# One 16 KB gather for each expert pick, four shared places, and the adds placed anew

## The chip, the core and the metric

The kernel runs on one core of a Trainium2 chip. The core has a matrix engine (TensorE, PE in the profile), a vector engine (VectorE, DVE), a scalar engine (ScalarE, ACT), GpSimd (POOL), a sync engine (SP) that mostly issues loads, and 16 DMA engines that move data between HBM and the on-chip memory. The metric is the device time of one execution, in microseconds (us).

## What is computed

Two transformer blocks run one after the other over 256 tokens of width 2048, all in float32. The part that matters here is the second half of the first block, a layer of 16384 small experts. For each token 8 heads pick 16 experts each, so 128 experts for a token, and each expert is one row of 2048 numbers in a "down" table and one in an "up" table:

```python
u = expert_down[ib]                       # rows of 2048, 128 for a token
act = jax.nn.gelu(jnp.einsum('td,thkd->thk', xb, u), approximate=False)
vv = expert_up[ib]
return jnp.einsum('thk,thkd->td', gb * act, vv)
```

So each pick costs a dot product with its down row, a gelu, a product with the gate `gb`, and an add of the weighed up row. Nothing is shared between tokens: the rows must be fetched for each of them, 256 x 128 x 2 rows of 8 KB, 537 MB.

## The kernel before

Tokens lie on the 128 partitions, in two tiles of 128 tokens (t = 0 and 1). A "pick" n (0 to 255) is one of the 128 expert choices of tile n // 128, for all of its 128 tokens at once. Every engine has its program written out by hand. For the picks they all run over the same list of ticks n = 0, 1, 2, ..., and between two ticks each engine does "beside" work from a table (`steps_beside_picks`): the first block's projections for tile 1, and the beginning of the second block for tile 0. Each engine works strictly in the order in which its program is written, and semaphores tie the engines together. The weights of the beside work come in units of 1 MB, which SP loads into four half-slots of the tile `W`, as PE uses up the units that lay there before.

For each pick, before the change:

- POOL gathers the down row (line 918, 1 MB: 128 rows of 8 KB) into one of three places (`down_row`, in the slots `W[:, 2]` and `W[:, 3]`). For that it waits until pick n - 3 has had its dot product (`dotted`). Then it gathers the up row (line 927, 1 MB) into one of three places (for n < 12) or four (`up_row`, in `W[:, 3]`, `XS`, and the half of `XT` that is free), once the pick that lay there has been added (`added` by PE, `added_dve` by VectorE).
- VectorE multiplies the down row with the tile's activations and sums (line 2838). This is the dot product, and it overwrites the row.
- ScalarE takes the gelu (line 2018), multiplies by the gate (line 2020), and for a pick of PE scales an identity matrix into a diagonal one (line 2026).
- Three picks of four are added by PE: four products of the diagonal matrix with the up row, 512 columns each, summed in PSUM (line 1579). Every fourth (n % 4 == 3) is added by VectorE straight into `H` (`add_weighed`, line 2587), and in VectorE's program this stands behind the dot product of the next pick. The very last pick, 255, is added in four pieces in `keep_sum` (line 2608).

At the end SP loads the first two units of the second block's tile 1 (`WHOLE_AGAIN`, 2 MB each) when the down row and the up row of pick 255 have landed, and the rest when all picks are dotted and added.

Of the kernel before, what the change touches and what calls it, by code (L numbers as in the profile page):

```python
# [34 lines left out]


DOWN_ROWS = 3
# [79 lines left out]

UP_ROWS = rows_of_up()
# [14 lines left out]
BY_DVE = [n for n in range(PICKS) if n % 4 == 3]  # L133
BY_PE = [n for n in range(PICKS) if n % 4 != 3]
# [259 lines left out]
def two_blocks(nc, A, consts, gains, turned_x, turned_keys, units_of_8, units_of_4, experts, out):  # L394
# [7 lines left out]
    with ctx:  # L402
# [8 lines left out]
        XT = sb("XT", [P, T2, D])  # L411
# [173 lines left out]
        down_in = [sem(f"down_in{b}") for b in range(DOWN_ROWS)]  # L585
        up_in = [sem(f"up_in{b}") for b in range(5)]
# [81 lines left out]

        def down_row(n):

            b = n % DOWN_ROWS
            return W[:, 2 + b // 2, (b % 2) * D:(b % 2 + 1) * D]

        def up_row(n):

            b = UP_ROWS[n][0]
            return (W[:, 3, D:2 * D], XS[:, 0, :], XS[:, 1, :], XT[:, 0, :], XT[:, 1, :])[b]

# [76 lines left out]
        def _(sp):  # L755
# [133 lines left out]
        def _(pool):  # L889
# [12 lines left out]
            down_t, up_t = A["peer_expert_down"][0], A["peer_expert_up"][0]  # L902
            pool.wait_ge(w_used, INDEX["query", 0, 0, 0] + 1)
            pool.wait_ge(merged, 4)
            for n in range(PICKS):
                if n == 0:
                    pool.wait_ge(idx_ready, 1)
                elif n == 2:
                    pool.wait_ge(w_used, INDEX["query", 0, 0, 1] + 1)
                elif n == 8:  # L910
                    pool.wait_ge(idx_ready, 2)
                elif n in STARTS:
                    pool.wait_ge(idx_ready, STARTS.index(n) + 2)
                row = bass.IndirectOffsetOnAxis(idx_all[:, n // P, n % P:n % P + 1], 0)
                if n >= DOWN_ROWS:
                    pool.wait_ge(dotted, n - DOWN_ROWS + 1)
                pool.sem_inc(gathers, 1)
                pool.indirect_dma_start(down_row(n), None, down_t, row).then_inc(down_in[n % DOWN_ROWS], 16)  # L918
                b, earlier, _ = UP_ROWS[n]
                if earlier in BY_DVE:  # L920
                    pool.wait_ge(added_dve, DVE_COUNT[earlier] + 1)
                elif earlier is not None:
                    pool.wait_ge(added, PE_COUNT[earlier] + 1)
                elif b >= 3:
                    pool.wait_ge(w_used, INDEX[("query", 1, 15) if b == 4 else ("query", 0, 3, 3)] + 1)
                pool.sem_inc(gathers, 1)
                pool.indirect_dma_start(up_row(n), None, up_t, row).then_inc(up_in[b], 16)  # L927
# [36 lines left out]
        def _(pe):  # L964
# [604 lines left out]
            for n in range(TICKS):  # L1569
# [3 lines left out]
                if n in BY_PE:  # L1573
                    m = PE_COUNT[n]
                    b, _, count = UP_ROWS[n]
                    pe.wait_ge(up_in[b], 16 * count)
# [599 lines left out]
        def _(dve):  # L2176
# [403 lines left out]
            def add_weighed(n):  # L2580

                b, _, count = UP_ROWS[n]
                h, j = H[:, n // P, :], n % TOPK
                dve.wait_ge(weight_ready, DVE_COUNT[n] + 1)
                dve.wait_ge(up_in[b], 16 * count)
# [3 lines left out]
            def keep_sum(t):  # L2589
# [11 lines left out]
                b, _, count = UP_ROWS[n]  # L2601
                dve.wait_ge(weight_ready, DVE_COUNT[n] + 1)
                dve.wait_ge(up_in[b], 16 * count)
# [225 lines left out]
            for n in range(TICKS):  # L2829
                if n < PICKS:  # L2830
# [4 lines left out]
                    dve.wait_ge(down_in[n % DOWN_ROWS], 16 * (n // DOWN_ROWS + 1))  # L2835
# [5 lines left out]
                    if n - 1 in BY_DVE:  # L2841
                        add_weighed(n - 1)
# [286 lines left out]
def by_pair(inputs):  # L3129
# [11 lines left out]
          "w_peer_query", "peer_sub_keys", "peer_expert_down", "peer_expert_up", "final_norm", "p_2",  # L3141
# [30 lines left out]
```

## Time and profile before

| | |
|---|---|
| median of 3 runs | 3183.75 us (3183.43 to 3183.8) |
| the profiled execution | 3185.79 us, of which its span is 3184.0 us |
| PE busy | 2911.4 us (91% of the span) |
| VectorE busy | 1243.7 us (39%) |
| DMA | 1206.67 MB, mean 379 GB/s |
| first and last gather issued | 503.2 and 2318.6 us |

The span is what the profile shows of the execution: all times "at x us" are counted from its start. The granted clock (PEclk) is the share of TensorE's full clock that it was given. A DMA share of 1.00 means that all 16 DMA engines had a packet in work all the time; the packets' times overlap a little, so the share goes slightly over 1. The stage of the picks takes 1815 us of the span, well over half of it. In the rows below, a group's idle time is that of the engine just before its instructions, with what ended it.

### The profile page before, as it was taken

The page shows a single profiled execution, that of the slowest core. Times are in us where ns is not written, and L with a number is a line of the kernel's source. Part 1 is how long each engine was busy: PE and PEld are TensorE (multiplying, and loading weights), DVE is VectorE, ACT ScalarE, POOL GpSimd, SP SyncE. Part 2 cuts the span into 40 slices and gives each one's busy share as a digit, 9 for nine tenths or more (in the row PEclk, how much of TensorE's full clock was granted, in tenths as well). Part 3 has the DMA queues.
Part 4 walks back from the last instruction along what each step waited for, and adds up shares of the span by engine and source line. Part 5 has one row for each costly group of instructions (what it writes and reads, how often), then busy time and mean ns, then how long its engine had stood idle before and what let it go on. Part 6 is the DMA issues. An engine that isn't in the chain of part 4 may idle for free.

```text
span 3184.0 us, 24031 instructions
## 1 busy us (share of the span) xinstructions
PE 2911.4 (91%) x8008; PEld 1288.6 (40%) x8008; DVE 1243.7 (39%) x1942; ACT 553.7 (17%) x1318; POOL 710.3 (22%) x657
## 2 busy tenths in 40 slices
PE   8999999899989989898687788887889999999999
PEld 3444444344444434344243333333344543333344
DVE  0201004535454443444865755644542232322220
ACT  1111001112121110111323211221222121000010
POOL 0000002323324222233544433333500010110000
PEclk9999999899999999999888988898899999999999
DMA  9877888999999999999999999999987689999972
GB/s 375 319 282 284 302 348 327 410 419 416 421 421 415 421 421 422 421 421 420 405 407 409 421 422 422 422 421 421 412 342 272 228 345 427 430 433 430 433 313 79
DMA packets 133331, 1206.67 MB, mean 379 GB/s; under 512 B 14784, under 2 KB 17392, under 8 KB 19312
## 3 DMA queue, kind: packets, MB, share of 16 engines
q1 hardware_dynamic: 59168, 668.03, 51.9%
q0 software_dynamic: 74064, 537.41, 41.0%
q8 instruction: 51, 0.84, 0.1%
q14 instruction: 48, 0.39, 0.0%
HBM read 1203.28 MB, written 2.10 MB: 379 GB/s over the span
## 4 chain that ended last, share of the span: by engine, by line
PE 50%; DMA 37%; DVE 5%; issue 4%; DVEq 2%; ACT 2%; POOL 1%; ACTq 0%; SPq 0%; POOLq 0%
DMA W<-in_peer_expert_down,big 27%; PE bank L1002 14%; DMA W<-experts 7%; PE bank L1579 7%; PE bank L992 6%; PE bank L1181 5%; PE bank L1672 5%; PE bank L1741 3%; PE bank L1069 3%; DVE W L2838 2%; PE bank L1655 2%; DVEq L2586 1%; PE bank L1695 1%; DMA W<-units_of 1%; DMA XT<-in_peer_expert_up,big 1%
## 5 line engine op out<-in xcount | busy, mean ns | idle before, releaser
L2838 DVE CUSTOM_DVE_ANT_0 W<-W,big 128x2048 f32<-128x2048 f32 x256 | 586.2, 2290 | 712.1 <-DMA W<-in_peer_expert_down,big 711.2
L918 POOL DMA_INDIRECT W<-in_peer_expert_down,big x256 | 339.9, 1328 | 1132.9 <-DVE small L2838 564.6
L1579 PE MATMUL bank<-XS,big 128*128 128x512 f32 x1024 | 477.3, 613 | 44.3 <-ACT big L2026 35.7
L1579 PE MATMUL bank<-XT,big 128*128 128x512 f32 x488 | 294.3, 759 | 179.3 <-ACT big L2026 160.2
L1579 PEld LDWEIGHTS bank<-XS,big 128*128 128x128 f32 x1024 | 197.8, 196 | 303.7 <-issue 283.9
L1002 PE MATMUL bank<-W,XT 128*128 128x512 f32 x672 | 294.4, 596 | 0.0
L2018 ACT ACTIVATE small<-small 128x1 f32<-128x1 f32 x256 | 51.9, 203 | 1227.9 <-DVE small L2838 1217.7
L1579 PEld LDWEIGHTS bank<-XT,big 128*128 128x128 f32 x488 | 116.5, 248 | 346.2 <-issue 243.2
L927 POOL DMA_INDIRECT XS<-in_peer_expert_up,big x130 | 160.7, 1236 | 310.4 <-PE bank L1579 240.5
L1672 PE MATMUL bank<-W,XS 128*64 128x512 f32 x1024 | 224.7, 593 | 2.7 <-DMA W<-experts 2.7
L992 PE MATMUL bank<-W,XT 128*128 128x512 f32 x480 | 210.8, 596 | 9.7 <-DMA W<-units_of 8.3
L1181 PE MATMUL bank<-W,XT 128*128 128x512 f32 x464 | 204.3, 593 | 3.0 <-ACT big L1827 1.7
L1002 PE MATMUL bank<-W,big 128*128 128x512 f32 x448 | 194.7, 593 | 1.7 <-ACT big L1809 1.0
L1002 PEld LDWEIGHTS bank<-W,XT 128*128 128x128 f32 x672 | 127.5, 191 | 154.0 <-issue 153.8
L1069 PE MATMUL bank<-W,XT 128*128 128x512 f32 x384 | 168.3, 592 | 1.9 <-ACT big L2061 1.9
L2587 DVE SCALAR_TENSOR_TENSOR H<-W,small,H 128x2048 f32<-128x2048 f32 x61 | 143.4, 2351 | 5.7
L1424 PE MATMUL bank<-W,XT 128*128 128x512 f32 x320 | 144.0, 593 | 0.0
L1069 PE MATMUL bank<-W,big 128*128 128x512 f32 x320 | 140.1, 592 | 0.0
L992 PEld LDWEIGHTS bank<-W,XT 128*128 128x128 f32 x480 | 91.0, 191 | 120.0 <-issue 109.2
L1672 PEld LDWEIGHTS bank<-W,XS 128*64 128x64 f32 x1024 | 72.5, 137 | 151.8 <-issue 139.4
L1181 PEld LDWEIGHTS bank<-W,XT 128*128 128x128 f32 x464 | 87.0, 190 | 109.0 <-issue 105.9
L1655 PE MATMUL bank<-big 128*128 128x512 f32 x272 | 130.6, 611 | 0.0
(410 smaller groups left out, 2405.2 us busy)
## 6 DMA issues: line engine op xcount, KB each, us to landing
W<-units_of SPq DMA_DIRECT2D x102, 2048.0 KB, 8.2
W<-experts SPq DMA_DIRECT2D x34, 4096.0 KB, 19.5
W<-units_of SPq DMA_DIRECT2D x128, 1024.0 KB, 9.8
big<-experts SPq DMA_DIRECT2D x16, 4096.0 KB, 16.6
W<-in_w_in SPq DMA_DIRECT2D x32, 1024.0 KB, 12.0
W<-in_w_ret_branch SPq DMA_DIRECT2D x16, 1024.0 KB, 12.5
W<-in_w_out SPq DMA_DIRECT2D x16, 1024.0 KB, 12.6
W<-in_w_peer_query SPq DMA_DIRECT2D x16, 1024.0 KB, 11.6
```

The source lines that it names most:

```text
L918: pool.indirect_dma_start(down_row(n), None, down_t, row).then_inc(down_in[n % DOWN_ROWS], 16)
L927: pool.indirect_dma_start(up_row(n), None, up_t, row).then_inc(up_in[b], 16)
L992: mm = pe.matmul(bank[q % 4][:, :], xt(8 * half + k, 0), slot(u)[:, k, :], start=half == 0 and k == 0, stop=half == 1 and k == 7)
L1002: mm = pe.matmul(out, lhs(k), slot(i)[:, k, :], start=first and k == 0, stop=last and k == ks - 1)
L1069: mm = pe.matmul(bank[4 + c][:, :], lhs, slot(i, D)[:, 0, c * CH:(c + 1) * CH], start=first, stop=last)
L1181: mm = pe.matmul(bank[4 + c][:, :], xt(ks * j + k, 1), slot(i, width)[:, k, c * CH:(c + 1) * CH], start=j == 0 and k == 0, stop=ks * j + k ...
L1424: mm = pe.matmul(bank[c][:, :], lhs(k), slot(i, 1024)[:, k, c * CH:(c + 1) * CH], start=first and k == 0, stop=last and k == 1)
L1579: mm = pe.matmul(bank[4 * (n // P) + c][:, :], DIAG[:, m % 4, :], up_row(n)[:, c * CH:(c + 1) * CH], start=n % P == 0, stop=n % P == P - 2)
L1655: pe.matmul(bank[t][:, :], SELT[:, buf, t * P:(t + 1) * P], YS[:, n * CH:(n + 1) * CH], start=True, stop=True).then_inc(scat_mm, 1)
L1672: mm = pe.matmul(bank[2][lo:hi, :], XTE[:, p, 8 * half + k, lo:hi], moving(half, e, k), start=half == 0 and k == 0, stop=half == 1 and k == 7)
L2587: STT(h, up_row(n), wts[:, j:j + 1], h, ALU.mult, ALU.add).then_inc(added_dve, 1)
L2838: dve.tensor_tensor_reduce(out=down_row(n), in0=down_row(n), in1=HN[n // P], scale=1.0, scalar=0.0, op0=ALU.mult, op1=ALU.add, accum_out=d ...
```

## The change

The two tables are joined on the host, the down row and the up row of an expert side by side, into one table `tables` with rows of 16 KB. One gather fetches both for a pick. It goes to one of four shared places of 16 KB (three while n < 12): `W[:, 2]`, `W[:, 3]`, the whole of `XS`, and a new row of 8 KB that lies between the two halves of `XT` and is used together with whichever half is free. A place becomes free when its pick is added, for the down half too; the wait on `dotted` is gone. The picks that VectorE adds are now added right behind their own dot product, and of the last twenty only pick 255 is VectorE's, so four picks (239, 243, 247 and 251) go to PE. The space for the new row comes from building the program with `dynamic_dma_scratch_size=8192`, which was left at its default before.

```diff
-def rows_of_up():
+def rows_of_picks():
     rows, seen = [], {}
     for n in range(PICKS):
-        spare = [3] if 12 <= n < P else [4] if n >= P else []
-        ring = [1, 2, 0] + spare
+        ring = [0, 1, 2, 3] if n >= 12 else [0, 1, 2]
...
-BY_DVE = [n for n in range(PICKS) if n % 4 == 3]
-BY_PE = [n for n in range(PICKS) if n % 4 != 3]
+BY_DVE = [n for n in range(PICKS) if n % 4 == 3 and (n < PICKS - 20 or n == PICKS - 1)]
+BY_PE = [n for n in range(PICKS) if n not in BY_DVE]
...
+        def both_rows(n):
+
+            b = ROWS[n][0]
+            if b < 3:
+                return XSf if b == 2 else W[:, 2 + b, :]
+            return xt_and_row[:, n // P:n // P + 2, :].rearrange("p t n -> p (t n)")
+
         def down_row(n):
-            b = n % DOWN_ROWS
-            return W[:, 2 + b // 2, (b % 2) * D:(b % 2 + 1) * D]
+            return both_rows(n)[:, 0:D]
...
-            sp.wait_ge(down_in[(PICKS - 1) % DOWN_ROWS], 16 * ((PICKS - 1) // DOWN_ROWS + 1))
+            sp.wait_ge(row_in[ROWS[PICKS - 1][0]], 16 * ROWS[PICKS - 1][2])
             load(WHOLE_AGAIN)
-            sp.wait_ge(up_in[UP_ROWS[PICKS - 1][0]], 16 * UP_ROWS[PICKS - 1][2])
             load(WHOLE_AGAIN + 1)
...
-                if n >= DOWN_ROWS:
-                    pool.wait_ge(dotted, n - DOWN_ROWS + 1)
-                pool.sem_inc(gathers, 1)
-                pool.indirect_dma_start(down_row(n), None, down_t, row).then_inc(down_in[n % DOWN_ROWS], 16)
-                b, earlier, _ = UP_ROWS[n]
+                b, earlier, _ = ROWS[n]
+                if b == 3 and earlier in range(P) and n >= P:
+                    pool.wait_ge(w_used, INDEX["query", 1, 15] + 1)
                 if earlier in BY_DVE:
                     pool.wait_ge(added_dve, DVE_COUNT[earlier] + 1)
                 elif earlier is not None:
                     pool.wait_ge(added, PE_COUNT[earlier] + 1)
...
-                pool.indirect_dma_start(up_row(n), None, up_t, row).then_inc(up_in[b], 16)
+                pool.indirect_dma_start(both_rows(n), None, A["tables"], row).then_inc(row_in[b], 16)
...
-                    if n - 1 in BY_DVE:
-                        add_weighed(n - 1)
+                    if n in BY_DVE and n < PICKS - 1:
+                        add_weighed(n)
...
-    nc = bacc.Bacc("TRN2", target_bir_lowering=False, num_devices=1)
+    nc = bacc.Bacc("TRN2", target_bir_lowering=False, num_devices=1, dynamic_dma_scratch_size=8192)
...
+    laid["tables"] = np.concatenate([np.asarray(inputs[name], np.float32)[0] for name in ("peer_expert_down", "peer_expert_up")], 1)
```

Three places in the order of the instructions show it. POOL's gathers in the middle of the picks, first before, then after (`dotted`, `added` and `added_dve` are the semaphores it waits on):

```order
L918 DMA W<-in_peer_expert_down,big 128x2048 [waits dotted]
L927 DMA W<-in_peer_expert_up,big 128x2048 [waits added_dve]
L918 DMA W<-in_peer_expert_down,big 128x2048 [waits dotted]
L927 DMA XT<-in_peer_expert_up,big 128x2048 [waits added]
L918 DMA W<-in_peer_expert_down,big 128x2048 [waits dotted]
L927 DMA XS<-in_peer_expert_up,big 128x2048 [waits added]
```

```order
28 L924 DMA xt_and_row<-tables,big 128x4096 [waits idx_ready,added]
29 L924 DMA W<-tables,big 128x4096 [waits added] x2
30 L924 DMA XS<-tables,big 128x4096 [waits added_dve]
31 L924 DMA xt_and_row<-tables,big 128x4096 [waits added]
32 L924 DMA W<-tables,big 128x4096 [waits added] x2
```

Two gathers of a pick have become one, twice as wide, that waits for an add alone. VectorE in the second half of the picks, before and then after ("ISA" of line 2838, or 2835 after, is the dot product, with a short read of its sum behind it; SCALAR_TENSOR_TENSOR is the add):

```order
992 L2838 ISA W,small<-W,big 128x2048 [waits diag_ready,down_in0]
993 L2838 ISA small 128x1
994 L2838 ISA W,small<-W,big 128x2048 [waits diag_ready,down_in1]
995 L2838 ISA small 128x1
996 L2838 ISA W,small<-W,big 128x2048 [waits diag_ready,down_in2]
997 L2838 ISA small 128x1
998 L2838 ISA W,small<-W,big 128x2048 [waits diag_ready,down_in0]
999 L2838 ISA small 128x1
1000 L2587 SCALAR_TENSOR_TENSOR H<-W,small,H 128x2048 [waits up_in0,weight_ready]
```

```order
992 L2835 ISA W,small<-W,big 128x2048 [waits diag_ready,row_in0]
993 L2835 ISA small 128x1
994 L2835 ISA W,small<-W,big 128x2048 [waits diag_ready,row_in1]
995 L2835 ISA small 128x1
996 L2835 ISA XS,small<-XS,big 128x2048 [waits diag_ready,row_in2]
997 L2835 ISA small 128x1
998 L2584 SCALAR_TENSOR_TENSOR H<-XS,small,H 128x2048 [waits row_in2,weight_ready]
```

The add has moved ahead of the next pick's dot product, so it waits for `weight_ready` (ScalarE) of the dot product just before it. PE at the last picks, after the change (`bank4` to `bank7` hold the sum):

```order
1906 L1576 MATMUL bank4<-W,big 128x512 [waits diag_ready,row_in1]
1907 L1576 MATMUL bank5<-W,big 128x512
1908 L1576 MATMUL bank6<-W,big 128x512
1909 L1576 MATMUL bank7<-W,big 128x512
1910 L1576 MATMUL bank4<-XS,big 128x512 [waits diag_ready,row_in2]
1911 L1576 MATMUL bank5<-XS,big 128x512
1912 L1576 MATMUL bank6<-XS,big 128x512
1913 L1576 MATMUL bank7<-XS,big 128x512
1914 L1576 MATMUL bank4<-xt_and_row,big 128x512 [waits diag_ready,row_in3]
```

The four products from `XS`, pick 251, are new on PE; before, VectorE added this pick between the dot products of picks 252 and 253.

## Rows read from the trace of the kernel before

**Rows 1.** The page: busy time and share, and GB/s of 40 slices.
```profile
PE 2911.4 (91%) x8008; PEld 1288.6 (40%) x8008; DVE 1243.7 (39%) x1942; ACT 553.7 (17%) x1318; POOL 710.3 (22%) x657
GB/s 375 319 282 284 302 348 327 410 419 416 421 421 415 421 421 422 421 421 420 405 407 409 421 422 422 422 421 421 412 342 272 228 345 427 430 433 430 433 313 79
```
**Rows 2.** Windows of 50 us: busy us (instructions) of each engine, clock, DMA.
```profile
core 0: us, PE busy (x) PEld busy (x) DVE busy (x) ACT busy (x) POOL busy (x), PEclk, DMA share, GB/s
750.00:800.00 50.00, 50.00 (x133) 23.27 (x132) 25.97 (x48) 11.73 (x31) 14.90 (x11) 1.00 1.01 422
...
1550.00:1600.00 50.00, 35.16 (x78) 14.95 (x77) 45.27 (x80) 19.06 (x40) 24.02 (x17) 0.88 1.00 398
...
1950.00:2000.00 50.00, 39.92 (x88) 17.26 (x88) 32.98 (x65) 10.22 (x26) 18.06 (x16) 0.90 1.01 422
...
2300.00:2350.00 50.00, 41.64 (x116) 20.54 (x117) 26.50 (x32) 11.75 (x24) 10.68 (x8) 0.87 0.98 382
```
**Rows 3.** DMA view of 1800 to 2250 us, gathers and loads in 8 KB packets.
```profile
DMA packets 26036, 189.63 MB, mean 421 GB/s; under 512 B 2896, under 2 KB 2896, under 8 KB 2896
```
**Rows 4.** DMA view of 35 to 65 us, mostly loads of 2 MB.
```profile
DMA packets 917, 12.84 MB, mean 428 GB/s; under 512 B 108, under 2 KB 108, under 8 KB 108
...
W<-units_of SPq DMA_DIRECT2D x4, 2048.0 KB, 15.3
```
**Rows 5.** DMA view of 2650 to 2900 us, loads of 4 MB alone.
```profile
DMA packets 3712, 108.00 MB, mean 432 GB/s; under 512 B 416, under 2 KB 416, under 8 KB 416
```
**Rows 6.** DMA views from 650, 900, 1500, 1800 us: queues; issues, us to landing.
```profile
q0 software_dynamic: 7665, 55.78, 53.8%
q1 hardware_dynamic: 6730, 48.97, 47.1%
...
W<-in_peer_expert_down,big POOLq DMA_INDIRECT x28, 21.7
...
W<-in_peer_expert_down,big POOLq DMA_INDIRECT x71, 21.5
...
W<-in_peer_expert_down,big POOLq DMA_INDIRECT x51, 13.0
...
W<-in_peer_expert_down,big POOLq DMA_INDIRECT x80, 15.5
```
**Rows 7.** Line 918 alone: its instructions' ns min/median/max, and its DMAs.
```profile
L918 POOL DMA_INDIRECT W<-in_peer_expert_down,big x256: 934/940/3042, 503.2 to 2316.4; - x128
...
DMA to landing us min/median/max: 5.7/15.5/26.7
```
**Rows 8.** Chain of waits, shares by line, 650 to 900, then 1800 to 2290.
```profile
by line: PE bank L1181 51.0%; PE bank L1579 24.0%; DMA W<-in_peer_expert_down,big 19.3%; DMA W<-units_of 6.3%; PE bank L1304 1.4%; DVEq L2474 1.0%; issue 0.9%; DVE W L2838 0.9%; PE bank L1202 0.8%; PE bank L1271 0.7%; PE bank L1270 0.7%; PE
...
by line: DMA W<-in_peer_expert_down,big 71.9%; issue 8.4%; PE bank L1579 6.4%; DVEq L2586 4.1%; DVE W L2838 3.8%; PE bank L1424 2.1%; DVEq L2464 0.7%; DVE H L2587 0.5%; ACT big L2026 0.3%; POOL XS L927 0.3%; POOL W L927 0.3%; POOL W L918 0.
```
**Rows 9.** Waits of the run and of 500 to 650 us: us, times, longest.
```profile
DVE W L2838 <- DMA W<-in_peer_expert_down,big: 711.2, 194, 7.7
...
POOL XS L927 <- PE bank L1579: 39.0, 5, 17.8
```
**Rows 10.** Timeline at picks 247 and 248: start, us, instruction, idle before.
```profile
2284.48 2.29 DVE L2838 CUSTOM_DVE_ANT_0 W<-W,big 128x2048 f32<-128x2048 f32 x1 [0.73 <-DMA W<-in_peer_expert_down,big]
...
2287.09 0.29 ACT L2020 ACTIVATE small<-small,big 128x1 f32<-128x1 f32 x1
...
2289.44 2.29 DVE L2838 CUSTOM_DVE_ANT_0 W<-W,big 128x2048 f32<-128x2048 f32 x1 [2.58 <-DMA W<-in_peer_expert_down,big]
...
2291.83 2.35 DVE L2587 SCALAR_TENSOR_TENSOR H<-W,small,H 128x2048 f32<-128x2048 f32 x1
...
2292.95 3.67 PE L1579 MATMUL bank<-XT,big 128*128 128x512 f32 x8 [2.57 <-ACT big L2026]
```
**Rows 11.** Chain of waits at the last pick: start, us, what.
```profile
2316.36 9.40 DMA W<-in_peer_expert_down,big
2325.79 2.29 DVE W L2838
```

More of the change, by code:

```diff
@@ L34 @@
 W2_F, W2_RX, W2_RG = 3072, 3080, 4104
-DOWN_ROWS = 3
 def order_of_units():
@@ L115, in rows_of_up @@
     return rows
-UP_ROWS = rows_of_up()
+ROWS = rows_of_picks()
 GROUPS = [(0, 0, 1), (0, 1, 1)] + [(g // 4, 2 * (g % 4), 2) for g in range(1, 8)]
@@ L410, in two_blocks @@
         H = sb("H", [P, T2, D])
-        XT = sb("XT", [P, T2, D])
+        xt_and_row = sb("xt_and_row", [P, 1 + T2, D])
+        XT = xt_and_row[:, 0:3:2, :]
         XS = sb("XS", [P, T2, D])
@@ L584, in two_blocks @@
             sem(n) for n in ("best_ready", "gate_exp", "idx_ready", "gate_ready"))
-        down_in = [sem(f"down_in{b}") for b in range(DOWN_ROWS)]
-        up_in = [sem(f"up_in{b}") for b in range(5)]
+        row_in = [sem(f"row_in{b}") for b in range(4)]
         gathers = sem("gathers")
@@ L907, in _ @@
                     pool.wait_ge(idx_ready, 1)
-                elif n == 2:
+                elif n == 1:
                     pool.wait_ge(w_used, INDEX["query", 0, 0, 1] + 1)
@@ L923, in _ @@
                     pool.wait_ge(added, PE_COUNT[earlier] + 1)
-                elif b >= 3:
-                    pool.wait_ge(w_used, INDEX[("query", 1, 15) if b == 4 else ("query", 0, 3, 3)] + 1)
+                elif b == 3:
+                    pool.wait_ge(w_used, INDEX["query", 0, 3, 3] + 1)
                 pool.sem_inc(gathers, 1)
-                pool.indirect_dma_start(up_row(n), None, up_t, row).then_inc(up_in[b], 16)
+                pool.indirect_dma_start(both_rows(n), None, A["tables"], row).then_inc(row_in[b], 16)
             pool.wait_ge(peer_done, 1)
@@ L1574, in _ @@
                     m = PE_COUNT[n]
-                    b, _, count = UP_ROWS[n]
-                    pe.wait_ge(up_in[b], 16 * count)
+                    b, _, count = ROWS[n]
+                    pe.wait_ge(row_in[b], 16 * count)
                     pe.wait_ge(diag_ready, m + 1)
@@ L2580, in add_weighed @@
             def add_weighed(n):
-                b, _, count = UP_ROWS[n]
+                b, _, count = ROWS[n]
                 h, j = H[:, n // P, :], n % TOPK
                 dve.wait_ge(weight_ready, DVE_COUNT[n] + 1)
-                dve.wait_ge(up_in[b], 16 * count)
+                dve.wait_ge(row_in[b], 16 * count)
                 dve.drain()
@@ L2600, in keep_sum @@
                 n = PICKS - 1
-                b, _, count = UP_ROWS[n]
+                b, _, count = ROWS[n]
                 dve.wait_ge(weight_ready, DVE_COUNT[n] + 1)
-                dve.wait_ge(up_in[b], 16 * count)
+                dve.wait_ge(row_in[b], 16 * count)
                 dve.drain()
@@ L2834, in _ @@
                         coming, steps = choose(5), 2
-                    dve.wait_ge(down_in[n % DOWN_ROWS], 16 * (n // DOWN_ROWS + 1))
+                    dve.wait_ge(row_in[ROWS[n][0]], 16 * ROWS[n][2])
                     if n >= BATCH:
```

6 lines of the change are left out of this document (2 added, 4 removed).

## The prediction

> **What bounds the kernel now.** I read the GB/s of the 40 slices first [rows 1]: from the eighth slice on, for some 1600 us, it stands near 421 GB/s, where the slices before it go up and down with PE's needs. Then the windows [rows 2]: in the stage of the picks the DMA share is 1.00 or 1.01 even where PE is idle a fifth of the time (39.92 of 50 us at 1950). So the 16 DMA engines are the limit there, and not a wait for any one transfer. The chain of waits agrees for the late part, where the landing of the down row is 71.9% of the chain, but not for 650 to 900 us, where two lines of PE make up 75% of it [rows 8] and PE is busy for all of 50 us at 750 [rows 2]. There PE and DMA are both full. VectorE is no bound on the whole: its dot products stood 711.2 us waiting for down rows [rows 9]. Only around 1550 us is it nearly full (45.27 of 50 us) [rows 2].
>
> So the question is what a byte of a gather costs the DMA engines, and whether they still always have one to fetch.
>
> **The rate.** In 8 KB packets the stage moves 189.63 MB in 450 us, 421.4 GB/s [rows 3]; a pick of 2 x 1 MiB (2.097 MB) takes 4.98 us of all engines. Larger packets went faster in the same trace: 428 GB/s with loads that are mostly 2 MB, 16 KB for a partition [rows 4], and 432 GB/s with 4 MB, 32 KB for a partition [rows 5]. At 428 a pick takes 4.90 us: 0.08 us less. The two ends give the same: let a pick cost a time V for its bytes and f for each packet (256 packets of 8 KB on 16 engines, so 16 on each). Then V + 16 f = 4.98, and with 32 KB packets (4 on each) V + 4 f = 2.097 / 432 = 4.85; so f = 0.010, and with 8 packets V + 8 f = 4.90 (an estimate from these rows). Bounds: nothing, if random rows don't gain what sequential loads do, and 0.12 us, the full step to 432. I take 0.08, since [rows 4] has packets of just this size.
>
> It counts where DMA alone is the limit. From 900 to 2290 us there are 71 + 51 + 80 = 202 picks [rows 6]: 202 x 0.08 = **16 us less**. For the 28 picks of 650 to 900 [rows 6] I take nothing, as PE is full there (with them, 2.2 us more).
>
> **The places.** A gather of 2 MB now waits for an add alone. What keeps the DMA engines busy is that gathers wait in their queue: from issue to landing took 13.0 us in the median in 1500 to 1800 and 15.5 in 1800 to 2290 [rows 6], where the quickest took 5.7 [rows 7]; the rest is queueing. What remains of that? For a pick of PE the time from dot product to end of the add is 2296.62 - 2289.44 = 7.2 us (dot 2.29, the two small steps and the diagonal of ScalarE, then 3.67 on PE) [rows 10]. Add 0.94 us for the gather's instruction [rows 7] and about 0.6 for semaphores: 8.7 us from landing to reissue. The quickest landing of a gather of 2 MB would be 5.7 + 2.5 = 8.2 us (an estimate: another 1 MB at 421 GB/s). Round trip 16.9 us. Four places give a place back every 4 x 490 / 80 = 24.5 us in 1800 to 2290, and 4 x 300 / 51 = 23.5 us in 1500 to 1800, so 7 us remain before the queue runs dry. That is enough in the mean, not in every burst. Before, the dot product began one gather (2.5 us) ahead of the up row's landing, and this head start is lost to PE's picks. VectorE's picks win instead: the add of pick 247 ran from 2291.83 to 2294.18, behind the next dot product, where its weight was ready at 2287.38 [rows 10]; right behind its own dot product it would end at 2289.7, 4.4 us earlier, at every fourth place. I charge **2.5 us** for bursts that now reach the bottom of the queue (bounds: 0 and 20, see the first rival).
>
> **VectorE's own wait.** At each of its 59 adds VectorE stands from the end of the dot product (2286.78 with its read) to the weight (2287.38) [rows 10], 0.6 us plus a semaphore: some 0.75 us, 44 us in all. Queued behind it are the dot products of the next picks and VectorE's beside work, for which ScalarE and PE wait. The cover is the 711.2 us for which it waits for rows anyway [rows 9]; without it all 44 would count. It is thin only near 1550 us; two or three adds lie there: **1 us**, at most 4.
>
> **The four adds that go to PE** are 4 x 3.67 = 14.7 us of PE [rows 10] in the last twenty picks, some 110 us in which PE is busy about 40 of 50 us [rows 2]. Hidden, and VectorE loses 4 x 2.35 us; if PE were full, it would cost 14.7. I take nothing.
>
> **The ends.** At the last pick the down row landed ahead of its up row, and the chain goes down row, dot product (2325.79), ScalarE, last adds [rows 11]. One row of 16 KB lands as a whole, when the up row would have: one more MB at 421 GB/s, **2.5 us later** (bounds 0 and 5). SP's two loads of the next stage wait for the same landing and shift by the same 2.5 us, beside the chain of the last adds and not behind it. At the start, with three places, POOL already waits for PE's adds, 39.0 us in five waits with one of 17.8 [rows 9]; a down row can no longer be fetched ahead of that. PE has the weights' products beside it: **1 us**, bounds 0 and 6.
>
> **At no cost:** 256 fewer gathers are as many fewer instructions of 0.94 us on POOL, which is busy 22% [rows 1, 7]. The smaller scratch: if POOL were held up at every gather as at its slowest (3.04 us), that would be 256 x 2.1 us more on POOL, less than the gathers it loses give back with its idle time [rows 1, 7]; nothing. The longer waits on POOL hold nothing but gathers.
>
> **Sum:** -16 + 2.5 + 1 + 2.5 + 1 = -9 us. The profiled execution has a span of 3184.0 us in 3185.79; the median of the runs is 3183.75. A difference made in the span shifts all three alike: 3183.75 - 9 = **3175 us**.
>
> **Rivals.** *The queue runs dry, slower.* The place is the bound wherever an add comes more than 7 us late, behind PE's beside work or a full VectorE. Already before, the rate sank in such stretches: 398 GB/s at 1550 and 382 at 2300 [rows 2], 405 to 409 in three slices [rows 1], so some 10 us are lost in them against 421. Against it speaks that no stretch lost more with nearly the same room (7 MB of places before, 8 now). If the loss grew threefold, to 30 us, the sum is -16 + 20 + 4.5 = +8: **3192 us**.
>
> *PE takes over.* If PE's full stretches up to 1500 us hand nothing on, only the 131 picks behind count: -10.5 + 7 = -3.5, **3180 us**. For it: the chain of 650 to 900 [rows 8]. Against: PE is not full in the mean (91% [rows 1]).
>
> *The packet's size does nothing for gathers* (the change doesn't do what it says): 0 + 4 to 7, **3189 us**. For it: no row shows a gather with other packets. Against: gathers and loads at 8 KB run at one rate, whichever has more of the queue.
>
> *Loads are crowded out.* While both queues were full, they shared nearly evenly, 53.8% and 47.1% [rows 6], gathers and loads both in 8 KB packets. With packets of 16 KB against 8 the gathers could get two thirds, and 1 MB of weights would take 7.5 us instead of 5.0 while both wait. Since the four places then fill and the gathers stop, the bytes are the same in sum; if PE stood for an eighth of that, 0.3 us at each of some 50 picks, 15 us are lost: **3190 us**. (The Trainium skill, DMA: Bandwidth & Descriptors, section Queues, rings and completion order, says that an engine takes turns between the queues by whole packets; by that rule this rival would hold in full, and the even shares above agree with it.)
>
> *More than forecast:* the earlier release of VectorE's places also fills the dips, and the gathers reach 432: 230 x 0.12 = 28 us less, 5 given back: **3161 us**.
>
> **How the numbers follow.** What a measurement of this kernel can tell from no change is about 0.2%, 6.4 us: faster is below 3177.4, slower above 3190.1. The forecast (3168 to 3180) has 0.42, of which 0.36 is below 3177.4; more than forecast 0.13; PE takes over 0.18 (0.03 faster); size does nothing 0.10 (0.03 slower); loads crowded out 0.05 (0.02 slower); the dry queue 0.12. Faster: 0.36 + 0.13 + 0.03 = 0.52. Slower: 0.12 + 0.03 + 0.02 and the forecast's bad tail 0.01 = 0.18. Same: 0.30. The range goes from 3160 (more than forecast included) to 3192, the dry queue's own time, beyond which half of that rival and little else lies.
>
> **What the profile of the changed kernel would show.** The rate: 427 to 429 GB/s instead of 421 in windows of 1800 to 2250; at 421 the first term is wrong. The places: a DMA share of 1.00 there; windows under 0.97 mean a dry queue. VectorE: its adds idle some 0.7 us each, waiting for ScalarE. The end: the last dot product 2 to 3 us later behind the last gather's issue than now. The loads: issue to landing of 1 MB weights well above today's. I would be wrong altogether if PE turned out to be busy 50 of 50 us throughout, or if POOL's gather instructions grew to several us.

## The result, and the profile after

The changed kernel took 3204.61 us in the median of 4 runs (3200.94 to 3205.61), beside 3183.59 us (3182.91 to 3183.8) for the kernel before: a ratio of 1.0062, interval 1.005 to 1.0074. It is slower by 21 us, where 9 us less were forecast, and above the range's upper end of 3192. The profiled execution took 3205.07 us with a span of 3203.3, 19.3 us more than before.

The page of the kernel after, its busy times and GB/s of 40 slices:

```profile
PE 2920.9 (91%) x8040; PEld 1290.0 (40%) x8040; DVE 1234.0 (39%) x1938; ACT 555.1 (17%) x1322; POOL 398.1 (12%) x401
...
DMA  9877897999999999999999999999987689999972
GB/s 372 316 282 289 299 350 315 391 417 424 425 425 397 425 413 411 422 402 426 399 397 409 410 427 427 426 426 424 416 321 268 230 337 429 431 432 431 432 314 79
DMA packets 96464, 1206.63 MB, mean 377 GB/s; under 512 B 10688, under 2 KB 13296, under 8 KB 15216
```

Beside [rows 1]: where the slices of the picks are good they are better than before, 424 to 427 instead of 421. But six slices between them fell, to 397, 413, 411, 402, 399 and 397, where the kernel before had 415, 421, 422, 421, 405 and 407. The bytes are the same, so the question is when the DMA engines stood. Two windows of the kernel before that [rows 2] does not have, then windows of the kernel after (columns as in [rows 2]):

```profile
600.00:650.00 50.00, 43.69 (x101) 19.79 (x102) 26.25 (x54) 7.10 (x21) 17.38 (x13) 0.90 0.97 398
950.00:1000.00 50.00, 41.02 (x98) 18.82 (x99) 29.17 (x24) 9.35 (x29) 24.40 (x16) 0.86 1.00 411
```

```profile
600.00:650.00 50.00, 41.62 (x101) 19.26 (x100) 28.33 (x56) 5.65 (x18) 11.80 (x7) 0.90 0.89 363
950.00:1000.00 50.00, 34.17 (x80) 15.47 (x81) 31.83 (x31) 11.65 (x31) 11.48 (x8) 0.83 0.93 387
1550.00:1600.00 50.00, 34.34 (x75) 15.23 (x76) 39.77 (x68) 14.21 (x34) 15.81 (x8) 0.81 0.95 390
1600.00:1650.00 50.00, 46.66 (x116) 22.28 (x115) 36.48 (x70) 17.24 (x35) 12.99 (x9) 0.86 0.94 378
1700.00:1750.00 50.00, 40.20 (x103) 18.26 (x102) 31.86 (x52) 12.99 (x35) 10.03 (x8) 0.93 0.95 398
1950.00:2000.00 50.00, 39.57 (x82) 16.65 (x81) 28.79 (x51) 6.39 (x22) 7.51 (x8) 0.88 1.01 426
2300.00:2350.00 50.00, 39.74 (x124) 19.55 (x124) 27.43 (x33) 12.73 (x36) 8.08 (x7) 0.97 0.92 376
```

The last two columns say it: at 1950 the share is 1.01 and the rate 426, 4 GB/s up on [rows 2], a little less than forecast. At 600, 950, 1550 to 1650, 1700 and 2300 the share is 0.89 to 0.95; in the same windows of the kernel before it was 0.97 to 1.00. In the part that is missing the DMA engines had nothing to fetch. The wait that keeps a gather from being issued is POOL's:

```profile
POOL W L924 <- PE bank L1576: 707.9, 115, 25.6
...
POOL xt_and_row L924 <- PE bank L1576: 537.3, 50, 20.9
...
DVE W L2835 <- DMA W<-tables,big: 409.4, 99, 10.4
...
DVE H L2584 <- ACT small L2017: 73.8, 59, 12.2
```

POOL's waits are no loss in themselves, as long as earlier gathers still lie in the queue. Three places of the timeline show where none did. The first is the start of the picks (start, us, engine, line, what, idle before):

```profile
504.76 1.03 POOL L924 DMA_INDIRECT W<-tables,big  x1 [430.96 <-DVE big L2538]
506.98 0.99 POOL L924 DMA_INDIRECT W<-tables,big  x1 [1.19 <-PE bank L1107]
508.28 0.94 POOL L924 DMA_INDIRECT XS<-tables,big  x1 [0.30 <-issue]
514.97 2.29 DVE L2835 CUSTOM_DVE_ANT_0 W<-W,big 128x2048 f32<-128x2048 f32 x1 [2.41 <-DMA W<-tables,big]
...
528.78 5.22 PE L1576 MATMUL bank<-W,big 128*128 128x512 f32 x8 [3.22 <-ACT big L2023]
...
534.82 0.94 POOL L924 DMA_INDIRECT W<-tables,big  x1 [25.60 <-PE bank L1576]
...
543.32 2.29 DVE L2835 CUSTOM_DVE_ANT_0 W<-W,big 128x2048 f32<-128x2048 f32 x1 [9.99 <-DMA W<-tables,big]
```

Three rows fill the three places by 509. The first dot product is over at 517, but ScalarE, held by other work that waited 12.11 us for PE, takes its gelu only at 527.60, and the place comes free only when PE has added the pick, at 534. POOL stands 25.60 us. VectorE has the fourth row at 543.32, after 9.99 us of nothing. The second place is in the middle:

```profile
956.89 1.03 POOL L924 DMA_INDIRECT XS<-tables,big  x1 [0.30 <-issue]
958.79 2.29 DVE L2320 TENSOR_TENSOR big<-big 128x2048 f32<-128x2048 f32 x1
961.00 2.28 DVE L2835 CUSTOM_DVE_ANT_0 xt_and_row<-xt_and_row,big 128x2048 f32<-128x2048 f32 x1
...
963.21 2.28 DVE L2835 CUSTOM_DVE_ANT_0 W<-W,big 128x2048 f32<-128x2048 f32 x1
...
964.50 5.82 PE L1576 MATMUL bank<-xt_and_row,big 128*128 128x512 f32 x8 [10.86 <-ACT big L2023]
...
972.47 0.94 POOL L924 DMA_INDIRECT xt_and_row<-tables,big  x1 [14.56 <-issue]
```

VectorE has beside work (line 2320 and others ahead of it) from 955.68 on. The dot product at 961.00 follows it without a wait for its row, which had landed by then. The weight comes behind it, and PE, 10.86 us without work, adds from 964.50 to 970.32. Only then does the place go back; POOL issued nothing from 957.92 to 972.47. (The profile names no releaser for this wait; in the program this gather, of pick 56, waits for that add alone.) In the slice of 5 us from 970 the DMA engines moved 98 GB/s (the DMA view of 900 to 1100 us):

```profile
GB/s 433 429 408 428 419 433 416 419 428 419 437 426 424 416 98 416 429 423 403 395 408 415 415 413 439 421 437 415 444 413 428 419 442 406 437 411 431 437 416 419
```

The third place is the end:

```profile
2325.99 2.44 POOL L924 DMA_INDIRECT W<-tables,big  x1 [6.07 <-PE bank L1576]
...
2329.42 0.94 POOL L924 DMA_INDIRECT XS<-tables,big  x1 [0.99 <-PE bank L1576]
...
2337.03 2.29 DVE L2835 CUSTOM_DVE_ANT_0 W<-W,big 128x2048 f32<-128x2048 f32 x1 [4.54 <-DMA W<-tables,big]
...
2342.03 2.29 DVE L2835 CUSTOM_DVE_ANT_0 XS<-XS,big 128x2048 f32<-128x2048 f32 x1 [2.70 <-DMA XS<-tables,big]
```

The last dot product starts at 2342.03, 16.2 us later than the 2325.79 of [rows 11]. I followed this lag over the picks, by the starts of pick n's dot product in both timelines: 7.8 us at pick 4, 6.5 at 12, 7.5 at 48, 13.2 at 104, 13.8 at 116, 19.8 at 144, 20.8 at 176, then down to 17.5 at 212 and 16.3 at 248. Single picks scatter by several us up to pick 172 (at 76 the lag is -3.2), so only the trend counts. It grows in three stretches, up to pick 12, from 48 to 104 and from 116 to 144, and falls in the one where the queue stays full, by 4.5 us in 72 picks.

### The profile page after: what moved, and what is told of

Read it like the earlier page. It is cut to its first block, busy times and chain, and to the rows that moved or that the text cites. A ratio compares the mean times of both kernels' runs of the same rounds, so it can differ in the third digit from the quotient of the medians.

```text
span 3203.3 us, 23587 instructions
## 1 busy us (share of the span) xinstructions
PE 2920.9 (91%) x8040; PEld 1290.0 (40%) x8040; DVE 1234.0 (39%) x1938; ACT 555.1 (17%) x1322; POOL 398.1 (12%) x401
## 4 chain that ended last, share of the span: by engine, by line
PE 59%; DMA 29%; DVE 4%; issue 4%; ACT 3%; DVEq 1%; ACTq 0%; POOL 0%; SPq 0%; POOLq 0%
PE bank L999 13%; PE bank L1576 12%; DMA xt_and_row<-tables,big 7%; PE bank L1066 7%; DMA W<-experts 7%; PE bank L989 6%; DMA XS<-tables,big 6%; PE bank L1669 5%; PE bank L1178 5%; DMA W<-units_of 4%; PE bank L1738 3%; DMA W<-in_w_in 2%; PE bank L1652 2%; PE bank L1692 1%; DMA W<-tables,big 1%
## 5 line engine op out<-in xcount | busy, mean ns | idle before, releaser
L1576 PE MATMUL bank<-W,big 128*128 128x512 f32 x1024 | 474.3, 609 | 40.3 <-ACT big L2023 40.1
L2835 DVE CUSTOM_DVE_ANT_0 W<-W,big 128x2048 f32<-128x2048 f32 x130 | 297.7, 2291 | 409.9 <-DMA W<-tables,big 409.4
L1576 PE MATMUL bank<-xt_and_row,big 128*128 128x512 f32 x488 | 282.9, 734 | 172.1 <-ACT big L2023 172.1
L924 POOL DMA_INDIRECT W<-tables,big x130 | 186.8, 1437 | 1175.5 <-PE bank L1576 707.9
L1576 PEld LDWEIGHTS bank<-W,big 128*128 128x128 f32 x1024 | 195.9, 195 | 298.9 <-issue 298.8
L999 PE MATMUL bank<-W,xt_and_row 128*128 128x512 f32 x672 | 294.8, 596 | 0.1
L989 PE MATMUL bank<-W,xt_and_row 128*128 128x512 f32 x480 | 212.0, 599 | 10.0 <-DMA W<-units_of 10.0
L1178 PE MATMUL bank<-W,xt_and_row 128*128 128x512 f32 x464 | 205.9, 594 | 5.1 <-DMA W<-units_of 3.2
L2835 DVE CUSTOM_DVE_ANT_0 XS<-XS,big 128x2048 f32<-128x2048 f32 x65 | 148.9, 2291 | 158.5 <-DMA XS<-tables,big 158.3
L999 PE MATMUL bank<-W,big 128*128 128x512 f32 x448 | 194.7, 593 | 1.7 <-ACT big L1806 1.0
L999 PEld LDWEIGHTS bank<-W,xt_and_row 128*128 128x128 f32 x672 | 127.4, 191 | 154.6 <-issue 153.5
L1066 PE MATMUL bank<-W,xt_and_row 128*128 128x512 f32 x384 | 171.5, 599 | 11.2 <-DMA W<-in_w_in 9.2
L2835 DVE CUSTOM_DVE_ANT_0 xt_and_row<-xt_and_row,big 128x2048 f32<-128x2048 f32 x61 | 139.6, 2288 | 92.6 <-DMA xt_and_row<-tables,big 92.5
L2584 DVE SCALAR_TENSOR_TENSOR H<-XS,small,H 128x2048 f32<-128x2048 f32 x57 | 134.1, 2352 | 72.4 <-ACT small L2017 72.4
L1066 PE MATMUL bank<-W,big 128*128 128x512 f32 x320 | 143.0, 600 | 7.2 <-DMA W<-in_w_ret_branch 4.3
L1421 PE MATMUL bank<-W,xt_and_row 128*128 128x512 f32 x320 | 144.0, 592 | 0.0
L989 PEld LDWEIGHTS bank<-W,xt_and_row 128*128 128x128 f32 x480 | 91.5, 192 | 121.0 <-issue 109.0
```

Of the source, the lines that this page charges most:

```text
L924: pool.indirect_dma_start(both_rows(n), None, A["tables"], row).then_inc(row_in[b], 16)
L989: mm = pe.matmul(bank[q % 4][:, :], xt(8 * half + k, 0), slot(u)[:, k, :], start=half == 0 and k == 0, stop=half == 1 and k == 7)
L999: mm = pe.matmul(out, lhs(k), slot(i)[:, k, :], start=first and k == 0, stop=last and k == ks - 1)
L1066: mm = pe.matmul(bank[4 + c][:, :], lhs, slot(i, D)[:, 0, c * CH:(c + 1) * CH], start=first, stop=last)
L1178: mm = pe.matmul(bank[4 + c][:, :], xt(ks * j + k, 1), slot(i, width)[:, k, c * CH:(c + 1) * CH], start=j == 0 and k == 0, stop=ks * j + k ...
L1421: mm = pe.matmul(bank[c][:, :], lhs(k), slot(i, 1024)[:, k, c * CH:(c + 1) * CH], start=first and k == 0, stop=last and k == 1)
```

## The experiments

The theories, as the expectations name them: **A**, a place that is held as a whole until its add comes free too late, and the gather queue runs dry; **B**, packets of 16 KB crowd out the weights' loads; **C**, the dot product starts later, because the row lands as a whole; **D**, VectorE stands at its adds for ScalarE. Each time is a median, with the ratio to the kernel before on the same chip (medians 3184.16 to 3184.91 us) and its interval. The first forms of g1, g2 and g3 (e1, e2 and e3, with the same expectations) gave no result.

**e4: VectorE's adds back behind the next dot product.** From the changed kernel:

```diff
-                    if n in BY_DVE and n < PICKS - 1:
-                        add_weighed(n)
+                    if n - 1 in BY_DVE:
+                        add_weighed(n - 1)
```

> The changed kernel with VectorE's adds put back behind the dot product of the next pick. Theory D (VectorE stands at its adds for ScalarE, and this holds up the dot products behind them): 3190 to 3198 us. If the earlier release of VectorE's places is worth more than the stall: 3206 to 3215 us. Theories A to C say nothing but a change within 5 us.

3201.76 us (3197.33 to 3212.13), 1.0059 [1.0037, 1.0082]. 2.9 us less than the changed kernel, well inside the intervals, and neither of the two ranges named. The edit undoes two things, VectorE's stall and the earlier release of its places, so this is their net: no gain or loss that can be told, and from the intervals some 9 us at most. D does not explain the 21 us.

**g1: two gathers of 8 KB rows into the halves of the four places.** All waits for an add stay, each half has its own semaphore, and the dot product waits for the down half alone:

```diff
+                wait_added()
                 pool.sem_inc(gathers, 1)
-                pool.indirect_dma_start(both_rows(n), None, A["tables"], row).then_inc(row_in[b], 16)
+                pool.indirect_dma_start(down_row(n), None, A["peer_expert_down"][0], row).then_inc(down_in[b], 16)
+                pool.sem_inc(gathers, 1)
+                pool.indirect_dma_start(up_row(n), None, A["peer_expert_up"][0], row).then_inc(up_in[b], 16)
...
-                    dve.wait_ge(row_in[ROWS[n][0]], 16 * ROWS[n][2])
+                    dve.wait_ge(*down_landed(n))
```

> The changed kernel with two gathers of 8 KB rows again for each pick, into the two halves of the same four places, each with a landing of its own; both halves of a place still wait for the add. Theory A (a place is held whole until the add, and the queue of gathers runs dry): nothing is gained, and the 0.08 us a pick of the 16 KB packets is lost: 3200 to 3212 us, with the GB/s still sinking below 400 in the windows from 600, 950, 1600 and 1700 us. Theory B (packets of 16 KB crowd out the loads of weights, PE falls behind, and the places fill behind it): 3184 to 3194 us, with 1 MB loads landing in about 12 us again instead of 15. Theory C (the dot product starts later, as the row lands whole): about 3190 us, since the down row lands ahead again.

3201.01 us (3196.64 to 3203.37), 1.0053 [1.0036, 1.007]. This is in A's range; B and C had it lower.

**g2: as g1, but the dot product waits for both halves.** From the changed kernel it differs in what comes with two gathers of 8 KB rows in place of one of 16 KB: the packets, a second instruction and landing for each pick, and SP's first load at the end, which waits for the down half alone:

```diff
                     dve.wait_ge(*down_landed(n))
+                    dve.wait_ge(*up_landed(n))
```

> As g1_two_gathers, but the dot product waits until both halves have landed, as in the changed kernel. It differs from the changed kernel in the packets alone, and from g1_two_gathers in the dot product's head start alone. Theory A: 3205 to 3215 us. Theory B: as g1_two_gathers within 3 us, 3184 to 3195 us. Theory C: as the changed kernel plus the rate's loss, some 3210 us, and 10 us or more above g1_two_gathers.

3229.69 us (3224.78 to 3232.91), 1.0137 [1.012, 1.0154]. It lies above every range named. C alone asked for 10 us or more above g1.

**g3: as g1, but the down half comes free with its dot product:**

```diff
-                wait_added()
+                if n not in SPLIT or n == P:
+                    wait_added()
+                elif earlier is not None:
+                    pool.wait_ge(dotted, earlier + 1)
                 pool.sem_inc(gathers, 1)
...
                     pool.indirect_dma_start(down_row(n), None, A["peer_expert_down"][0], row).then_inc(down_in[b], 16)
+                    if n != P:
+                        wait_added()
                     pool.sem_inc(gathers, 1)
```

`SPLIT` holds all picks here; pick 128 (`P`) alone still waits for the add.

> As g1_two_gathers, but a down half is free for its next gather when its pick is dotted, as before the change; the up half when it is added. So there are four down places and four up places, one down place more than before the change, with the adds placed as in the changed kernel. Theory A: 3178 to 3186 us, no slower than before the change, 15 us or more below g1_two_gathers. Theory B: as g1_two_gathers within 4 us. Theory C: the same.

3188.2 us (3186.34 to 3191.18), 1.0012 [1.0002, 1.0021]. It is 12.8 us below g1, nearly the 15 us that A asked for, and more than the 4 us of B and C.

The three with the changed kernel make a closed set of steps, each good to some 6 to 8 us by the intervals. From g3, holding the down half until the add costs 12.8 us (g1). Waiting for both halves ahead of the dot product costs another 28.7 us (g2). One gather of 16 KB rows in place of two of 8 KB then gives 25.1 us back (the changed kernel). So A and C are both there, C is the larger in this order of steps (the joint wait with down halves that come free early was not run), and the larger gather does gain, but less than the two losses that come with it. Windows of g1 and then of g2 show the share of the engines:

```profile
950.00:1000.00 50.00, 36.42 (x90) 16.94 (x91) 30.35 (x29) 8.71 (x28) 20.62 (x16) 0.86 0.93 382
1550.00:1650.00 100.00, 80.33 (x197) 36.85 (x197) 74.41 (x131) 31.52 (x69) 55.76 (x35) 0.89 0.97 390
```

```profile
950.00:1000.00 50.00, 31.09 (x69) 13.72 (x69) 29.01 (x31) 15.60 (x35) 20.15 (x16) 0.80 0.90 366
1550.00:1650.00 100.00, 73.14 (x179) 33.80 (x178) 75.26 (x130) 31.94 (x68) 56.37 (x34) 0.85 0.96 372
```

and of g3:

```profile
950.00:1000.00 50.00, 38.29 (x95) 17.69 (x96) 30.03 (x30) 8.33 (x26) 24.00 (x15) 0.86 0.97 395
1550.00:1650.00 100.00, 80.88 (x203) 36.89 (x201) 76.11 (x134) 31.54 (x69) 63.67 (x39) 0.90 1.00 406
```

With each wait taken back the share climbs: 0.90, 0.93, 0.97 at 950 and 0.96, 0.97, 1.00 at 1550. It speaks against B as the cause that g2, with the waits of the changed kernel and 8 KB packets for gathers and loads alike, is slower and not faster. Its 1 MB units of weights landed 11.4 us after their issue between 650 and 900 us (g1: 11.1), much as before the change.

**h1: a fourth down place, and nothing else.** g3 with the adds as they were before the change; against the kernel before it has a fourth place for down rows and the smaller scratch:

```diff
-BY_DVE = [n for n in range(PICKS) if n % 4 == 3 and (n < PICKS - 20 or n == PICKS - 1)]
+BY_DVE = [n for n in range(PICKS) if n % 4 == 3]
...
-                    if n in BY_DVE and n < PICKS - 1:
-                        add_weighed(n)
+                    if n - 1 in BY_DVE:
+                        add_weighed(n - 1)
```

> g3_halves_free with the adds as before the change: VectorE takes every fourth pick to the end, behind the next pick's dot product. So it is the kernel before with a fourth down place and the smaller scratch, and nothing else. Theory A alone (what was lost is the places and the head start, and the new placing of the adds costs the 4 us left in g3_halves_free): 3180 to 3185 us. If the placing of the adds is worth nothing either way: 3186 to 3190 us, and the loss of 4 us has to lie in the start, where three whole places came for n < 12.

3183.37 us (3181.96 to 3187.89), 0.9996 [0.9987, 1.0005]: no change that can be told, and in A's range. The scratch and the fourth place together do nothing that shows, and h1 can stand as the base for what follows.

**h2: whole rows of 16 KB where the queue stays full,** picks 172 to 247, the rest as in h1:

```diff
-SPLIT = [n for n in range(PICKS) if True]
+SPLIT = [n for n in range(PICKS) if n < 172 or n >= 248]
```

> h1_fourth_down_place with gathers of 16 KB rows for the picks 172 to 247 alone, the stretch in which the changed kernel kept its queue full. The term of the prediction that held there (0.07 us a pick) gives 5 us less than h1_fourth_down_place: 3176 to 3182 us. If the round trip of a place is the bound there too: 3186 us or more.

3180.91 us (3177.91 to 3187.89), 0.9989 [0.998, 0.9998]. It is in the range named. This is the only version below the kernel before by its interval, by some 3 us, and barely. Against h1 it is 2.5 us by the medians, where 76 picks at 0.08 make 6; the two intervals overlap, so the gain against h1 is not shown by the time. The rate is seen in the trace. The window 1950 to 2000 us of h1, then of h2:

```profile
1950.00:2000.00 50.00, 41.26 (x88) 17.81 (x88) 32.97 (x65) 10.54 (x27) 19.65 (x16) 0.87 1.01 421
```

```profile
1950.00:2000.00 50.00, 42.12 (x90) 18.30 (x91) 33.52 (x65) 10.24 (x27) 9.09 (x8) 0.87 1.01 425
```

Both have a share of 1.01; the rate alone differs. Over 1800 to 2250 us, again h1 and then h2, the gain is smaller:

```profile
DMA packets 26038, 189.62 MB, mean 421 GB/s; under 512 B 2900, under 2 KB 2900, under 8 KB 2900
```

```profile
DMA packets 15971, 190.41 MB, mean 423 GB/s; under 512 B 1776, under 2 KB 1776, under 8 KB 1776
```

The 0.79 MB more are worth 1.9 us, about what the time shows. In h2 the queue runs dry even here: one slice of 11 us falls to 360 GB/s. POOL had stood 10.54 us before the gather at 2151.74 into `XS`, whose pick VectorE had added from 2147.24 to 2149.59, behind the next dot product, which had itself waited 5.41 us for its row.

**h3: g3 without the four adds on PE,** VectorE's adds behind their own dot product to the end:

```diff
-BY_DVE = [n for n in range(PICKS) if n % 4 == 3 and (n < PICKS - 20 or n == PICKS - 1)]
+BY_DVE = [n for n in range(PICKS) if n % 4 == 3]
```

> g3_halves_free with VectorE's adds to the end of the picks, right behind their own dot products; against g3_halves_free it shows what moving four adds to PE is worth, against h1_fourth_down_place what the place of the add in VectorE's order is worth. Theory: the four adds nothing (3187 to 3190 us), the order 3 us in h1's favour.

3186.58 us (3183.13 to 3190.52), 1.0005 [0.9995, 1.0014]. Against g3 1.6 us less, against h1 (the old order of the adds) 3.2 us more; both within the intervals. The time is 0.4 us below the range named, and the order is worth what was expected, but neither is told from nothing.

**h4: the changed kernel without the four adds on PE,** the same edit of `BY_DVE`.

> The changed kernel with VectorE's adds to the end of the picks, so without the four adds on PE. If those are hidden, as predicted: within 3 us of the changed kernel, 3202 to 3208 us. If VectorE's relief was worth something at the end: 3206 to 3214 us.

3210.1 us (3205.03 to 3214.14), 1.0083 [1.0068, 1.0098]. 5.5 us more than the changed kernel, in the range named for a relief of VectorE, but with intervals that overlap: where a place waits for its add, PE's adds at the end may help; in the split version (h3) the sign is the other. Neither is shown.

**j1 to j4: whole rows in one stretch at a time,** the rest as in h1. Picks 12 to 115:

```diff
+SPLIT = [n for n in range(PICKS) if not 12 <= n < 116]
```

> h1_fourth_down_place (3183.4 us) with gathers of 16 KB rows, and places held whole until the add, for the picks 12 to 115 alone: the stretch in which PE multiplies the wide weights beside the picks. In the traces the changed kernel fell 9 us behind the kernel before here. Theory (a place held whole while PE is behind lets the queue run dry): 3189 to 3196 us. If the loss of the changed kernel comes from elsewhere and only shows here: 3180 to 3186 us, as 104 picks gain up to 0.08 us each.

The first 12 picks:

```diff
+SPLIT = [n for n in range(PICKS) if n >= 12]
```

> h1_fourth_down_place with 16 KB gathers for the first 12 picks alone, when there are three places. The prediction charged 1 us, the traces show 5 us at pick 12. Theory: 3186 to 3190 us; by the prediction's term 3183 to 3186 us.

The last 8:

```diff
+SPLIT = [n for n in range(PICKS) if n < 248]
```

> h1_fourth_down_place with 16 KB gathers for the last 8 picks alone. The prediction charged 2.5 us for the last row, which lands whole: 3185 to 3187 us. The traces show 4 to 5 us between the last dot product and the end: 3187 to 3190 us.

Picks 116 to 171:

```diff
+SPLIT = [n for n in range(PICKS) if not 116 <= n < 172]
```

> h1_fourth_down_place with 16 KB gathers for the picks 116 to 171 alone, where VectorE is nearly full and few weights are loaded. Theory: the traces show some 6 us lost here, 3187 to 3192 us. If only PE's stretch loses: 3179 to 3184 us, a gain of up to 4 us by the rate.

Measured, with the difference of the ratio to h1's 0.9996 worked into us (times 3184), each good to some 4 us:

| whole rows in picks | median us (range) | ratio [interval] | against h1 |
|---|---|---|---|
| 0 to 11 (j2) | 3189.84 (3187.64 to 3194.76) | 1.0018 [1.0009, 1.0027] | +7.0 us |
| 12 to 115 (j1) | 3189.79 (3184.98 to 3199.04) | 1.0017 [1.0008, 1.0027] | +6.7 us |
| 116 to 171 (j4) | 3189.39 (3185.93 to 3193.86) | 1.0016 [1.0007, 1.0025] | +6.4 us |
| 172 to 247 (h2) | 3180.91 (3177.91 to 3187.89) | 0.9989 [0.998, 0.9998] | -2.2 us |
| 248 to 255 (j3) | 3190.9 (3187.2 to 3194.58) | 1.002 [1.0011, 1.0029] | +7.6 us |

j1, j2 and j4 are in the ranges of their theories, j3 is 0.9 us above its own. The five sum to +25.5 us, where whole rows everywhere give 21.0 against h1 (the changed kernel, 0.0066) or 27.7 (h4, 0.0087). Both have VectorE's adds elsewhere than these versions, and h1's own interval enters the sum five times: against the kernel before itself the five sum to 19.1 us, the changed kernel to 19.7. Within that, the loss is accounted for by stretch. 20 picks at the two ends cost 14.6 us, 160 in the middle 13.1, and 76 gain 2.2.

## Why the prediction was wrong

**The step that failed** is the places, charged at 2.5 us for bursts, together with the ends, charged at 1 and 2.5. The same two things lie behind all three: a place held as a whole until its add, and a row that lands as a whole. The first is the first rival's mechanism; its sum, +8, was still too low, as it kept the whole -16 for the rate and the ends at their small charges.

- *The places* (+2.5 charged, bounds 0 and 20). Measured: 13.1 us in picks 12 to 171 (j1 and j4), and that is net of whatever the rate gave back there. The working took the round trip of a place, 16.9 us, from a quiet stretch, found 7 us of room against a mean of 24, and named a burst as the exception. In that round trip no time stood for a landed row that waits for VectorE, nor for a gelu or an add that waits for ScalarE or PE. The timelines at 957 us (VectorE) and at 517 us (ScalarE and PE) show them. With separate places the down row's place was back with the dot product. The chain of ScalarE and PE behind it held up only the up row, and the down row behind that one in POOL's order: at the start of h1 one more down row was ahead by it. The argument against the rival set 7 MB of places before beside 8 now, and not when each of them comes free.
- *The head start* was named in one sentence ("the dot product began one gather (2.5 us) ahead of the up row's landing, and this head start is lost") and then set off against VectorE's earlier release. It had no price of its own. g2 gives it one: 28.7 us, where places are held until the add. That VectorE's places come free earlier (undone in e4, together with VectorE's stall) shows no net gain.
- *The start* (+1, bounds 0 and 6): 7.0 us (j2). I looked at the 39.0 us that POOL waited before [rows 9] and not at what was fetched beside those waits. In h1 POOL issues the fourth down row at 515.37, right behind the first dot product, and VectorE has it at 538.77; in the changed kernel at 534.82 and 543.32.
- *The end* (+2.5, bounds 0 and 5): 7.6 us (j3). The step that was looked at is right: from the last gather's issue (2329.42) to its dot product (2342.03) are 12.6 us, before about 9.4 from the last down row's gather [rows 11], so 3.2 more. What was missed is that the last gathers are themselves issued later, each behind an add (6.07 us idle at 2325.99).

**The rate** (-16 us) was nearly right as a rate, 426 GB/s in 1800 to 2250 us against 421 [rows 3], where 427 to 429 were forecast. A pick takes 0.06 us less by it, not 0.08:

```profile
DMA packets 15807, 191.72 MB, mean 426 GB/s; under 512 B 1740, under 2 KB 1740, under 8 KB 1740
```

The lag falls by 4.5 us in the 72 picks from 176 to 248, 0.062 us a pick where 0.08 was taken (0.077 in the steady part, from 20.1 at pick 178 to 15.0 at 244). But it was counted for 202 picks. The rate was up in other full windows too (425 GB/s against 420 in 650 to 900 us, where nothing had been counted), but only in some 76 picks on end did the share stay at 1.00 and the gain remain. Elsewhere the change itself took away the condition on which the term rested.

**VectorE's own wait.** 73.8 us in 59 adds, 1.25 us each instead of 0.75, with one of 12.2. Whether the cover held is not shown by itself: e4, which takes these waits away and the early release with them, is 2.9 us faster and not told apart. **The four adds** were put at nothing; -5.5 us (h4) and +1.6 (h3) leave that open. **POOL** is as said: 398.1 us busy instead of 710.3 and the instructions no longer than before, 935/940/3062 ns for the places in `W` against [rows 7].

```profile
L924 POOL DMA_INDIRECT W<-tables,big x130: 935/940/3062, 504.8 to 2326.0; - x130
...
DMA to landing us min/median/max: 7.9/14.1/24.9
```

The quickest landing rose from 5.7 us [rows 7] to 7.9, close to the 8.2 of the working. The Trainium skill, DMA: Bandwidth & Descriptors, section Anatomy of one DMA — SWDGE (gpsimd) path, puts such a DMA at a fixed 2.0 us plus its bytes at 436 GB/s, and says that the semaphore moves only when the last byte has landed; by that (an estimate) a row pair would come 2.4 us after a single row, and the trace, with 2.2, agrees in the step. The level is higher in the trace: 5.7 us from the issue for 1 MB, where the sum of the Trainium skill gives 4.4 (an estimate). The fixed cost of the Trainium skill, paid once instead of twice, would speak for the joint gather; the runs show that the late signal (28.7 us) and the place held as a whole (12.8 us) together cost more than the joint gather gave (25.1 us).

**Loads are crowded out.** Its first half is seen. In 650 to 900 us the 1 MB units landed 15.3 us after their issue instead of 11.1, and PE waited for weights a little longer. In 900 to 1500 us it waited for weights where it had not (before, PE's weight loads stood 0.2 us in all for them):

```profile
PEld bank L1066 <- DMA W<-in_w_in: 16.1, 10, 4.5
...
PE bank L1066 <- DMA W<-in_w_in: 9.2, 6, 3.6
```

But the queues' shares in 650 to 900 us were 54.2 and 46.5%, as even as before [rows 6], and g2, without the large packets and with units that land at 11.4, is 25.1 us slower than the changed kernel. So on balance the large packets aren't what made the kernel slower. What the crowding costs by itself is inside those 25.1 us, and was not taken apart. (By the rule that the prediction cites from the Trainium skill, DMA: Bandwidth & Descriptors, Queues, rings and completion order, turns by whole packets would have given the gathers two thirds while both queues had work, an estimate; over the stretch the trace shows no such share, though the later landing goes in its direction.)

**Not tried:** a fifth place, which would cost memory that is in use. Whether a place is lost mainly to VectorE's beside work or to PE's was seen at single places of the timeline and not separated by a run.

## What to carry to other kernels

Before two transfers are joined into one, ask of each part when its consumer could begin and when its space came back; the joined one lands with its last byte and is released by its last reader. A rate that is read in a saturated stretch counts only where the stretch stays saturated after the change, so reckon the slack of the buffers window by window, at the start and the end first, and not from mean round trips. Where a change gains in one stretch and loses in the others, try it in that stretch alone (h2, by some 3 us).

## What the runs showed that was not expected

One more wait on a transfer already on its way, the up half's ahead of the dot product, cost 28.7 us in 256 picks (g1 to g2), though VectorE was idle for 61% of the span in the changed kernel. Twelve picks of 256 at the start cost 7.0 us and eight at the end 7.6, as much as a hundred in the middle. And with the waits alike, one gather of 16 KB rows was worth 25.1 us against two of 8 KB (g2 to the changed kernel, good to some 7 us), more than the step from 421 to 426 GB/s explains over all picks (256 x 0.06 = 15 us). What the rest is was not settled; the start shows one candidate, that beside the weights' loads the larger gathers land sooner. With the first gather 0.6 us earlier than in g2, the first three picks have their dot products at 514.97, 522.35 and 529.72 us, in g2 at 516.93, 526.87 and 536.45.
